# Sums of squares for twelve norms: eight TensorE products with ones, or VectorE adds and two products

## What was changed

Twelve of the sixteen norms in the two FFNs that are summed in this way (all but the two at the start and the two of the last blocks of p = 1 and p = 3) are summed over their 8 tiles on VectorE into an f32 accumulator. The accumulators are tiles that are free in the down stage: `tmp` for the next half's input and `sg` for the output. VectorE then writes the sum as two bf16 parts into the halves of an `rstd` tile (or `sg`), and TensorE multiplies each part with ones. ScalarE's ring of square tiles now waits for whichever engine read the tile. The scaling of the next half's input on VectorE (`vector_scaled`) is issued three tiles a step from step 10 on, between the adds. At the start of p = 1 and p = 3 ScalarE does one norm's Ln and Exp after each of the first two Silus; before, it did both after the first.

```diff
+def on_pe(p, bi):
+    return p % 2 == 1 and bi == 1
...
+def vector_add_square(k, acc, c):
...
+    dve.wait_ge(k.act_sq, i + 1)
+    n = k.sq_user[i][1]
+    if c:
+        dve.wait_ge(k.dve_add, k.n_dve.acc[acc.name])
+        dve.tensor_tensor(acc[:], acc[:], k.sq[i % 4][:], ALU.add).then_inc(k.dve_add, 1)
+    else:
+        dve.tensor_copy(acc[:], k.sq[i % 4][:]).then_inc(k.dve_add, 1)
+    k.n_dve.acc[acc.name] = n
...
+def vector_split_sum(k, acc):
...
+    dve.tensor_copy(hi, acc[:]).then_inc(k.dve_sum, 1)
+    dve.wait_ge(k.dve_sum, s + 1)
+    dve.tensor_tensor(lo, acc[:], hi, ALU.subtract).then_inc(k.dve_sum, 1)
...
+def tensor_sum(k, r, bank):
...
+    pe.wait_ge(k.dve_sum, 2 * s + 2)
+    pe.matmul(bank[:, :], k.ones_d[:], hi, start=True, stop=False)
+    pe.matmul(bank[:, :], k.ones_d[:], lo, start=False, stop=True).then_inc(k.pe_sum, 1)
...
 def scalar_square(k, src):
...
-        act.wait_ge(k.pe_sq, i - 3)
+        act.wait_ge(*k.sq_user[i - 4])
...
 def tensor_ffn(k, fi):
...
-                if j == 0 and bi == 0 and half == 1:
-                    tensor_down_square(k, fi, 0, 7, 1)
-                    if fi == 0:
+                if j == 0 and half == 1:
+                    pe.wait_ge(k.act_sq, squares_before(p, 0))
+                    tensor_post_sum(k, fi, 0, bi)
+                    if fi == 0 and bi == 0:
                         tensor_s2(k, 0, k.pb[5][:, 0:NS])
...
-            if g:
+            if g and on_pe(p, steps[g - 1][1]):
                 tensor_down_square(k, fi, half, *steps[g - 1])
-                if p < 3 and g <= 8:
-                    for b in range(2):
-                        tensor_squares(k, k.pb[b], g - 1, (k.act_silu, 44 * (p + 1)))
+            if p < 3 and g == 9:
+                pe.wait_ge(k.act_silu, 44 * (p + 1))
+                for b in range(2):
+                    tensor_sum(k, (2, 6, 10)[p] + b, k.pb[b])
+            if half == 1 and g == 12:
+                tensor_post_sum(k, fi, 1, 0)
...
 def scalar_ffn(k, fi):
...
-                if half == 1 and j == 0 and bi == 0:
-                    scalar_half_end(k, fi, 0)
-                    if fi == 0:
+                if half == 1 and j == 0:
+                    scalar_rstd(k, k.pb[4] if bi == 0 else k.pb[7], 0)
+                    k.n_act.tmp += 8
+                    if fi == 0 and bi == 0:
                         scalar_s2_rs(k, 0, k.pb[5][:, 0:NS])
...
+def vector_down_sums(k, p):
...
+    for g in range(16):
+        if p < 3 and g >= 10:
+            for i in range(3 * (g - 10), min(16, 3 * (g - 9))):
+                vector_scaled(k, ln, b0 + i // 8, i % 8)
...
+        if not on_pe(p, bi):
+            vector_add_square(k, k.sg[bi], dc)
+        if p < 3 and g < 8:
+            for b in range(2):
+                vector_add_square(k, k.tmp[b], g)
+        if p < 3 and g == 7:
+            for b in range(2):
+                k.n_dve.norm = r0 + b
+                vector_split_sum(k, k.tmp[b])
...
+        if g == last or p % 2 == 0 and g == last - 1:
+            k.n_dve.norm = (4, 8, 12, 14)[p] + bi
+            vector_split_sum(k, k.sg[bi])
```

More of the change, by code:

```diff
@@ L62, in __init__ @@
         self.tmp_free = {}
+        self.acc = {}
 class K:
@@ L168, in _build @@
     k.dve_head = sem("dve_head")
+    k.dve_sum, k.pe_sum = sem("dve_sum"), sem("pe_sum")
+    k.dve_add = sem("dve_add")
     k.act_sq, k.pe_sq, k.act_ln, k.act_rstd = sem("act_sq"), sem("pe_sq"), sem("act_ln"), sem("act_rstd")
@@ L183, in _build @@
     k.last_x = [0, 0]
+    k.sq_user = square_users(k)
     sync_all(k)
@@ L203 @@
 NSS = 6
-F1_NORM, F1_SQ = 10, 80
+F1_NORM, F1_SQ, F1_PE = 10, 80, 24
 class Carve:
@@ L550, in vector_ada, with squares_at, square_users, squares_before @@
                                      ALU.mult).then_inc(k.dve_coef, 1)
+def on_pe(p, bi):
+    return p % 2 == 1 and bi == 1
+def squares_at(p, g):
+    s = [("post", down_steps(p)[g][1])]
+    if p < 3 and g < 8:
+        s += [("pre", 0), ("pre", 1)]
+    return s
+def square_users(k):
+    users, pe, dve = [(k.pe_sq, i + 1) for i in range(16)], 16, 0
+    for p in range(4):
+        for g in range(16):
+            for kind, b in squares_at(p, g):
+                if kind == "post" and on_pe(p, b):
+                    pe += 1
+                    users.append((k.pe_sq, pe))
+                else:
+                    dve += 1
+                    users.append((k.dve_add, dve))
+    return users
+def squares_before(p, g):
+    n = 16
+    for q in range(4):
+        for h in range(16):
+            if (q, h) == (p, g):
+                return n
+            n += len(squares_at(q, h))
+    return n
+def vector_add_square(k, acc, c):
+    dve = k.nc.vector
+    i = k.n_dve.sq
+    k.n_dve.sq += 1
+    while k.sq_user[i][0] is not k.dve_add:
+        i = k.n_dve.sq
+        k.n_dve.sq += 1
+    dve.wait_ge(k.act_sq, i + 1)
[3 more added lines that the diff above has]
+        dve.tensor_tensor(acc[:], acc[:], k.sq[i % 4][:], ALU.add).then_inc(k.dve_add, 1)
+    else:
+        dve.tensor_copy(acc[:], k.sq[i % 4][:]).then_inc(k.dve_add, 1)
+    k.n_dve.acc[acc.name] = n
+def vector_split_sum(k, acc):
+    dve = k.nc.vector
+    r = k.n_dve.norm
+    k.n_dve.norm += 1
+    hi, lo = sum_parts(k, r)
+    s = 2 * SUMS.index(r)
+    dve.wait_ge(k.dve_add, k.n_dve.acc[acc.name])
+    dve.tensor_copy(hi, acc[:]).then_inc(k.dve_sum, 1)
+    dve.wait_ge(k.dve_sum, s + 1)
+    dve.tensor_tensor(lo, acc[:], hi, ALU.subtract).then_inc(k.dve_sum, 1)
+SUMS = (2, 3, 4, 5, 6, 7, 8, 10, 11, 12, 13, 14)
+def sum_parts(k, r):
+    t = (k.sg[1] if r in (8, 14) else k.rstd[r % 2])[:].bitcast(BF16)
+    return t[:, 0:512], t[:, 512:1024]
+def tensor_sum(k, r, bank):
+    pe = k.nc.tensor
+    s = SUMS.index(r)
+    hi, lo = sum_parts(k, r)
+    pe.wait_ge(k.dve_sum, 2 * s + 2)
+    pe.matmul(bank[:, :], k.ones_d[:], hi, start=True, stop=False)
+    pe.matmul(bank[:, :], k.ones_d[:], lo, start=False, stop=True).then_inc(k.pe_sum, 1)
 def tensor_squares(k, bank, c, first_free):
@@ L560, in tensor_squares @@
     k.n_pe.sq += 1
+    while k.sq_user[i][0] is not k.pe_sq:
+        i = k.n_pe.sq
+        k.n_pe.sq += 1
     if c == 0 and first_free:
@@ L577, in scalar_square @@
     act.activation(out=k.sq[i % 4][:], in_=src, func=AF.Square).then_inc(k.act_sq, 1)
-    return i + 1
+    return k.sq_user[i][1]
 def scalar_rstd(k, bank, summed):
@@ L585, in scalar_rstd @@
     k.n_act.norm += 1
-    act.wait_ge(k.pe_sq, summed)
+    if r in SUMS:
+        act.wait_ge(k.pe_sum, SUMS.index(r) + 1)
+    else:
+        act.wait_ge(k.pe_sq, summed)
     if r >= 2:
@@ L765, in tensor_ffn @@
             pe.wait_ge(k.dve_act, (p + 1) * 44 - 1 + bi)
+            if g >= 2:
+                pe.wait_ge(k.act_sq, squares_before(p, g - 2) + 1)
             if g < 2:
@@ L865, in tensor_down_square, with tensor_post_sum @@
 def tensor_down_square(k, fi, half, dc, bi):
+    tensor_squares(k, k.pb[7], dc, (k.act_ln, (6, 14)[fi]))
+def tensor_post_sum(k, fi, half, bi):
     pe, p = k.nc.tensor, 2 * fi + half
[L868 to L884, removed]
+    if p == 0 and bi == 0:
+        pe.wait_ge(k.dve_sgu, NJ)
+    elif p == 1:
+        pe.wait_ge(k.act_s1, 5)
+        pe.wait_ge(k.act_ln, 5)
+    elif p == 2 and bi == 0:
+        pe.wait_ge(*k.sa.after("rso"))
+    elif p == 2:
+        pe.wait_ge(k.m["postL"], 4)
+        pe.wait_ge(*k.sd.after("osb"))
+    elif p == 3:
+        pe.wait_ge(k.act_ln, 13)
+    tensor_sum(k, (4, 8, 12, 14)[p] + bi, k.pb[4] if bi == 0 else k.pb[7])
 def scalar_ffn(k, fi):
@@ L903, in scalar_ffn @@
                     act.wait_ge(k.m["xadd"], 16)
+                if n in (44, 45, 132, 133):
+                    act.wait_ge(k.dve_sum, 2 * SUMS.index({44: 4, 45: 5, 132: 12, 133: 13}[n]) + 2)
                 act.activation(out=k.sg[n % 2][:], in_=k.pb[n % 2][:], func=AF.Silu).then_inc(k.act_silu, 1)
@@ L1065, in vector_ffn @@
             k.n_dve.tmp_free = {i: (k.m["xadd"], 32) for i in range(2)}
[L1066 to L1075, removed]
+        vector_down_sums(k, p)
         if p == 1:
@@ L1082, in vector_ffn @@
         vector_half_residual(k, 3, 1, 64)
+def vector_down_sums(k, p):
+    dve = k.nc.vector
+    steps = down_steps(p)
+    last = max(g for g in range(16) if not on_pe(p, steps[g][1]))
+    r0 = (2, 6, 10, 14)[p]
+    if p < 3:
+        ln, b0 = NEXT[p // 2, p % 2]
+    for g in range(16):
+        if p < 3 and g >= 10:
+            for i in range(3 * (g - 10), min(16, 3 * (g - 9))):
+                vector_scaled(k, ln, b0 + i // 8, i % 8)
+                if p == 2 and i == 5:
+                    vector_sample_end(k, 1)
+        dc, bi = steps[g]
+        if p < 3 and g == 0:
+            for b in range(2):
+                if b in k.n_dve.tmp_free:
+                    dve.wait_ge(*k.n_dve.tmp_free[b])
+        if not on_pe(p, bi):
+            vector_add_square(k, k.sg[bi], dc)
+        if p < 3 and g < 8:
+            for b in range(2):
```

(17 more changed lines are left out.)

## The computation

```python
def rms_norm(x, w):
    x32 = x.astype(jnp.float32)
    y = x32 * lax.rsqrt(jnp.mean(x32 * x32, axis=-1, keepdims=True) + EPS)
    return (y * w.astype(jnp.float32)).astype(x.dtype)

def swiglu(h, w_gate, w_up, w_down):
    return (jax.nn.silu(h @ w_gate) * (h @ w_up)) @ w_down
...
    h = modulate(rms_norm(x, ln_ffn1_pre), sh1, sc1)
    x = x + 0.5 * g1 * rms_norm(swiglu(h, ffn1_w_gate, ffn1_w_up, ffn1_w_down), ln_ffn1_post)
```

## Where the time went without the edit

| what | value |
|---|---|
| time, median of 3 runs | 1453.25 us (1452.54 to 1510.64) |
| profiled execution, its time | 1452.96 us |
| its span on the slowest core | 1451.9 us |
| TensorE busy | 1309.7 us (90%) |
| VectorE busy | 625.6 us (43%) |
| ScalarE busy | 634.4 us (44%) |
| down matmuls, L774 | 312.3 us, 379 ns mean |
| products of squares with ones, L564 | 38.4 us, 404 ns mean, 114 records |
| TensorE's share of the chain that ended last | 74% |

### Its profile

The page is one execution under the profiler, slowest core; times in us unless marked ns, Lnnn a source line. Parts: engine busy times, 40 slices in busy tenths (PEclk is TensorE's granted clock), DMA queues, the critical chain, the costliest instruction groups (busy, mean ns, idle before and its releaser), DMA issues.

```text
span 1451.9 us, 25015 instructions; the slowest of 8 cores (1445.4 to 1451.9 us)
## 1 busy us (share of the span) xinstructions
PE 1309.7 (90%) x8224; PEld 632.7 (44%) x8377; DVE 625.6 (43%) x1162; ACT 634.4 (44%) x1071; POOL 269.0 (19%) x511
## 2 busy tenths in 40 slices
PE   1599999999999997778898887899999999999994
PEld 0245444444444443334454443344444444444441
DVE  2312121035422016888888888476630035422006
ACT  3511112362121345778988888742232461111212
POOL 2122221112221122111222121111112111111120
PEclk9999999999999998999999998999999999999997
DMA  9898775459996469455677674646964756744374
GB/s 192 151 199 115 110 106 73 66 82 130 150 143 96 68 101 129 71 81 86 99 109 103 102 107 69 99 76 130 195 116 72 121 81 118 143 73 70 56 113 138
DMA packets 101308, 157.45 MB, mean 108 GB/s; under 512 B 10560, under 2 KB 33600, under 8 KB 101184
## 3 DMA queue, kind: packets, MB, share of 16 engines
q0 software_dynamic: 73008, 129.86, 61.7%
q1 hardware_dynamic: 28176, 25.99, 6.1%
HBM read 272.59 MB, written 13.05 MB: 197 GB/s over the span
## 4 chain that ended last, share of the span: by engine, by line
PE 74%; DVE 10%; issue 7%; ACT 4%; DMA 3%; DVEq 1%; ACTq 0%; SPq 0%
PE pb L741 21%; PE pb L730 20%; PE pb L774 20%; PE pb L1603 4%; DMA xT_sb<-xT 3%; PE pb L1672 2%; PE pb L564 2%; DVE tmp L621 2%; DVE regC L2225 1%; DVE regC L2269 1%; PE pb L427 1%; DVE sg L2156 1%; PE pb L826 1%; PE pb L837 1%; PE pb L824 1%
## 5 line engine op out<-in xcount | busy, mean ns | idle before, releaser
L741 PE MATMUL pb<-regA,ring 128*128 128x512 bf16 x1386 | 331.2, 380 | 1.2
L730 PE MATMUL pb<-regA,ring 128*128 128x512 bf16 x1352 | 324.9, 379 | 7.4 <-ACT regA L607 3.5
L774 PE MATMUL pb<-regC,ring 128*128 128x512 bf16 x1386 | 312.3, 379 | 3.0 <-DVE modpart L538 1.4
L1039 DVE TENSOR_TENSOR regC<-sg,pb 128x512 bf16<-128x512 f32 x176 | 121.0, 688 | 400.9 <-PE pb L741 369.0
L904 ACT ACTIVATE sg<-pb 128x512 f32<-128x512 f32 x176 | 105.0, 597 | 413.2 <-PE pb L730 407.1
L741 PEld LDWEIGHTS pb<-regA,ring 128*128 128x128 bf16 x1408 | 138.1, 98 | 167.0 <-issue 1.9
L774 PEld LDWEIGHTS pb<-regC,ring 128*128 128x128 bf16 x1408 | 137.0, 98 | 164.5 <-issue 1.2
L730 PEld LDWEIGHTS pb<-regA,ring 128*128 128x128 bf16 x1408 | 129.5, 97 | 147.4 <-issue 5.7
L1603 PE MATMUL pb<-regA,ring 128*128 128x512 bf16 x616 | 156.4, 396 | 11.4 <-ACT regC L1936 3.7
L922 ACT ACTIVATE regB<-pb 128x512 f32<-128x512 f32 x64 | 38.2, 596 | 201.2 <-PE pb L774 195.4
L399 POOL DMA_DIRECT2D ring<-w_down x120 | 63.5, 538 | 298.5 <-PE pb L774 185.8
(11 more groups left out here) (256 smaller groups left out, 1321.4 us busy)
## 6 DMA issues: line engine op xcount, KB each, us to landing
ring<-w_in POOLq DMA_DIRECT2D x96, 256.0 KB, 4.9
ring<-w_gate POOLq DMA_DIRECT2D x88, 256.0 KB, 5.6
ring<-w_up POOLq DMA_DIRECT2D x88, 256.0 KB, 5.5
ring<-w_down POOLq DMA_DIRECT2D x80, 256.0 KB, 5.1
ring<-w_ada POOLq DMA_DIRECT2D x72, 256.0 KB, 6.9
ring<-w_out POOLq DMA_DIRECT2D x40, 256.0 KB, 4.7
xT_sb<-xT SPq DMA_DIRECT2D x4, 2048.0 KB, 34.0
ring<-w_down POOLq DMA_DIRECT2D x40, 192.0 KB, 4.5
```

Of the source, the lines that this page charges most:

```text
L730: mm = pe.matmul(pg[:], wg[:, c, :], k.hT[bi][:, c, :], start=(c == 0), stop=(c == 7))
L741: mm = pe.matmul(pu[:], wu[:, c, :], k.hT[bi][:, c, :], start=(c == 0), stop=(c == 7))
L774: mm = pe.matmul(py[:], wd[j // 8][:, j % 8, :], k.actT[bi][:, j, :], start=(j == 0), stop=(j == NJ - 1))
L1039: dve.tensor_tensor(k.actT[bi][:, j, :], k.sg[n % 2][:], k.pb[2 + n % 2][:], ALU.mult).then_inc(k.dve_act, 1)
```

## Timing with the edit

Faster: a run takes 1.1% less time than it did.

The changed kernel takes 1438.03 us, the median of four runs (1436.89 to 1575.43), against 1452.89 us of the kernel before, also the median of four (1452.31 to 1510.64). The ratio of the runs is 0.9891 with a 95% interval of 0.9862 to 0.9919, so it is 14.9 us faster, 1.1% of the time. The two high maxima are runs in which one die was granted a lower TensorE clock; they are left out of every ratio here, and without them the medians are 1452.54 and 1437.53 us, 15.0 apart.

What follows compares the result with a forecast made beforehand. The prediction took TensorE to set the pace in the down stages, with no waiting for transfers. Products saved 15.6 us and borders cost 1 us, so -14.6 us in sum: 1438.6 us forecast, range 1434 to 1446.

Steps and rivals of the forecast that it cites:

- The step on the count and the pitch: Down stages: 96 products out, 24 in, so 72 fall out at 0.216 us each, 15.6 us in TensorE's order.
- The step that VectorE's adds hide: Down stages: three adds of 692 ns take 2.1 us of a step of about 4.75 us, so they hide.
- the two splits after step 7: Down stages, on VectorE: 2.8 us of work that has until the end of step 9, so it hides.
- the price of the borders between the two halves of each FFN: Two borders between halves: VectorE's last add and split, sample norm behind them, ScalarE's extra switch; 0.5 us each, 1 together.
- The strongest way to the other side: Three shared stages: late VectorE stalls ScalarE's ring, PSUM copies come late; 16 steps each lose 0.4 us, 19 in all, about 1457.

## Looking back

### Why the prediction was right in the sum, and which step was off

The main cause is TensorE's pitch, the time from one matmul's start to the next. In the down stages TensorE hardly waits (busy for 81.28 of 81.30 us in the first with the change); it has the clock at its upper level (granted 1.00), and each product of a squared tile with ones takes 0.216 us of its time. The change takes 72 of them out, 15.6 us, and the time fell by 14.9 us (ratio 0.9891, interval 0.9862 to 0.9919). With 72 idle products put back beside all the rest of the change, the kernel took 1453.34 us, 1.0009 of the kernel before; the three down stages that got 24 each grew by 5.18, 5.18 and 5.19 us. With 72 products narrowed from 512 to 16 columns in the old kernel and nothing added on VectorE, it took 1437.26 us, a ratio of 0.9900 where the pitch alone gave 0.9905.

The step on the count and the pitch was right. It forecast 15.6 us; by stage, the first and third down stage each lost 5.83 us, which is 27 products at 0.216, and three products more stand in the gate stage behind each.

The step that VectorE's adds hide was right for the steps of the down stages. With a second 0.69 us operation behind each of the 96 adds, the first and third down stage stayed at 81.27 and 78.85 us. It was too wide for one sum: in the second down stage TensorE starts a sum 0.13 us late already with the change, just behind its split (VectorE's writing of the sum as two bf16 parts), and waits 0.77 us with the doubled adds. The forecast had looked at the two splits after step 7, which have two steps of time, not at this one, which has one.

The step that was mis-sized is the price of the borders between the two halves of each FFN, put at 0.5 us each for VectorE's last add and split, the sample norm's work behind them, and ScalarE's extra switch between Silu and Ln. Beside the 0.65 us of the three added products, the gate stage behind the first border (first FFN) gained 0.95 us and that behind the second lost 0.90. At the first, TensorE had waited 1.14 us for a sample norm that stood behind two norms' Ln and Exp on ScalarE. The three added products fell into that wait, and with the second norm's sum and its Ln and Exp moved one round later the rest of it went, at the price of a new wait of 0.30 us for VectorE's sample squares; with the old order of TensorE's sums and ScalarE's norms put back, the stage took 0.41 us more. At the second, nothing waited before, so the added products cost their 0.65 us. Besides, the sample's input had been put behind the last add and split on VectorE, and TensorE waited 0.73 us for it; with those three short operations moved ahead of the add, the stage fell by 0.89 us. So the sample norm's work behind VectorE's long operations, which the forecast had named, cost 0.9 us there and not 0.5. No wait of TensorE for ScalarE's extra switches is seen at either border, although each table load is 1.28 us on ScalarE.

That the sum came within 0.6 us (1438.6 forecast) is in part luck, because these two nearly cancel. Beside the products, the two border stages, the second and the last down stage leave over -0.95, +0.90, +0.26 and +0.32 us, +0.5 together, where 1 us was forecast: a total near the mark from terms of opposite sign. And the mixer stage alone, in which no kernel here adds or takes away work, took between 372.18 and 375.44 us in the six profiles, so a miss as small as 0.6 us says little.

The strongest way to the other side, that VectorE runs late and stalls ScalarE's ring of squares, did not happen: VectorE waited 114.7 us for squares ahead of one group of its adds.

### What to carry to other kernels

Where one engine is busy all through a stage at full clock, count the instructions that leave its order and multiply by their pitch; a sum over a few tiles can go to an engine that is idle there, at three times the length of each operation (690 ns against 216), as long as its end is due later. Look then at the borders, not at the average: each one has its own last wait, and work added in front of a consumer is free where it already waits for something else and costs its full length where it doesn't. Small operations that another engine needs soon belong ahead of the new long ones in the queue, which was worth 0.89 us here.

### What the runs showed of the hardware

Two things were not expected. In the last down stage, which lost 0.98 us where its six products make 1.30, three of them were worth less than a pitch: with a product behind the 22 narrow sample matmuls, the next step begins 0.78 us after their start (0.56 + 0.22), and without it not 0.56 but 0.66 us after, which three steps in a row show. Three times 0.1 us make the missing 0.32. The timeline of the changed kernel:

```profile
1378.59 0.70 PE L942 MATMUL pb<-actsT,ring 128*128 128x16 bf16 x22
1379.15 0.38 PE L660 MATMUL pb<-sq,ones_d 128*128 128x512 bf16 x1
1379.37 4.91 PE L876 MATMUL pb<-regC,ring 128*128 128x512 bf16 x22
1384.12 0.70 PE L942 MATMUL pb<-actsT,ring 128*128 128x16 bf16 x22
1384.78 4.91 PE L876 MATMUL pb<-regC,ring 128*128 128x512 bf16 x22
1389.52 0.70 PE L942 MATMUL pb<-actsT,ring 128*128 128x16 bf16 x22
1390.18 4.91 PE L876 MATMUL pb<-regC,ring 128*128 128x512 bf16 x22
1394.93 0.70 PE L942 MATMUL pb<-actsT,ring 128*128 128x16 bf16 x22
1395.59 4.69 PE L876 MATMUL pb<-regC,ring 128*128 128x512 bf16 x21
```

In these steps the next matmul uses weights newly loaded into the ring. In the first down stage, where the same weights serve two steps, the next step begins 0.56 us after the narrow matmuls' start (240.47 to 241.03). That a wait for the ring is the 0.1 us was not tried.

The other is VectorE's split of a sum into two bf16 parts. By shape, its subtractions and copies in the first down stage:

```profile
L627 DVE TENSOR_TENSOR rstd<-tmp,rstd 128x512 bf16<-128x512 f32 x2 | 1.4, 692 | 0.2
...
L625 DVE CAST rstd<-tmp 128x512 bf16<-128x512 f32 x2 | 0.8, 421 | 0.0
```

The copy from f32 to bf16 takes 421 ns and not the 690 of an add, so two splits are 2.2 us where the forecast put 2.8. The Trainium skill, "VectorE: DVE Perf Modes", section "The perf-mode tier table (the rule you actually need)", lets a copy of f32 within SBUF run at twice the rate of an f32 operation on two tensors. The trace agrees in the direction: 421 against 692 ns for one instruction of 512 columns, a factor of 1.64, here for a copy of f32 into bf16.
